# Mixture-of-experts stage of a two-layer trunk: expert groups taken in another order, with one weight semaphore per lane and a hand-over at each group's end

## The chip, the cores and the metric

One NeuronCore of a Trainium2 chip runs the whole program. The metric is the device time of one execution in microseconds (us); lower is better.

## The reference, cut to what matters

The program is one inference step of two identical layers on 640 tokens (128 context, 512 latent) of width 1024, in float32. Each layer has a mixer (three attention and state-space branches) and then a mixture of experts. Only the latter is touched:

```python
def moe_ffn(h, p):                       # t: 640 x 1024
    s = sigmoid(t @ p["w_router"])                       # 32 experts
    _, idx = top_k(s + p["b_router"], 4)
    ...                                  # gates: weight of each chosen expert
    hg = einsum("nd,edf->nef", t, p["w_e_gate"])         # 32 x 1024 x 128
    hu = einsum("nd,edf->nef", t, p["w_e_up"])           # 32 x 1024 x 128
    routed = einsum("nef,efd->nd", silu(hg) * hu * gates, p["w_e_down"])  # 32 x 128 x 1024
    shared = (silu(t @ p["w_s_gate"]) * (t @ p["w_s_up"])) @ p["w_s_down"]
    return routed + shared
```

Which experts a token goes to is known only when the router has run, so the kernel sorts tokens to experts on the chip.

## The kernel before

**Tiles and lanes.** `stage_tail` (L2007) computes the router, sorts, and runs the experts, once in each of the two layers. The 32 experts are ranked by how many tokens chose them (L2519 to L2522), the fullest first, and every four neighbours in rank make a group: group 0 holds the four fullest experts, group 7 the four emptiest. The four experts of a group are its lanes. A tile is 128 slots, 32 for each lane, and is worked on by 32x128 pieces of the TensorE array side by side. Two tiles are one turn of a loop (`UNROLL = 2`). A group takes as many turns as its fullest expert needs at 64 tokens a turn (`t_of`, L2523). The counts are only known on the chip: DVE writes for each group the number of turns up to its end into `m.words` (L2535, L2563), and each engine reads them into a register with `value_load` (`turns`, L2066). From the same numbers comes `begin` (L2537 to L2541), the first slot of each group.

**The tile loop.** TensorE's block is L2322 to L2338. For each tile: `up` (L2291, gate and up products, 8 k-steps x 4 lanes, each two instructions), `turn` of the next tile (L2279: eight transposes of gathered rows), `turn_hidden` (L2304), `down` (L2309). ScalarE and VectorE copy and multiply between these (L2390 to L2424, L2582 to L2609). GpSimd fetches the rows of a coming tile from `h_rows` by an indirect DMA (`gather`, L2129) and stores a finished tile's rows to `y_rows` by another (`scatter`, L2143); its queue holds them in the order gather(j), scatter(j-2), gather(j+1), scatter(j-1), so that a gather stands behind the scatter ahead of it.

**The weights.** A group's weights are four times gate, up and down, twelve transfers of 512 KB (6.29 MB). There are eight places for one expert's weights, so two groups fit: group s uses places 4 (s mod 2) to 4 (s mod 2) + 3 (`slots`, L2048 to L2050; they lie in the tensors `ring`, `hT` and `out_xn`). SyncE issues all transfers in its own order (L2112 to L2125): for group s it first reads the four expert numbers (`expert`, L2094), then waits until the `up` of all tiles of group s-2 is done (`tile_up`, L2119) and issues eight gate and up transfers (`load_up`), then waits for `tile_down` (L2123) and issues the four down transfers (`load_down`). TensorE waits for the eight before a group's loop (`up_full`, L2329) and for the four only ahead of the first `down` (`down_full`, L2336).

```python
            for s in range(GROUPS):
                last = turns(pe, s)
                pe.wait_ge(sem(f"up_full{s % 2}"), 2 * LANES * 16 * (s // 2 + 1))
                with pe.Fori(first, last) as i:
```

The groups are taken in the order 0 to 7. When all tiles are stored, `stage_combine` (L2612) adds up each token's rows.

Of the kernel before, what the change touches and what calls it, by code (L numbers as in the profile page):

```python
# [16 lines left out]
ALU = mybir.AluOpType  # L17
# [3 lines left out]
P = 128  # L21
# [134 lines left out]
def spread(ap, axis, n):  # L156

    ap = ap.unsqueeze(axis)
    shape = list(ap.shape)
    shape[axis] = n  # L160
    return ap.broadcast_to(shape)
# [79 lines left out]
class AdaJob:  # L241
# [20 lines left out]
    def load(self, eng, i):  # L262
        if i < len(self.which):
            a = self.which[i] * SEC
            eng.dma_start(self.slot[:, :].rearrange("p (k n) -> p k n", k=KT),
                          self.cx.w["w_ada"][self.L, :, a:a + SEC].rearrange("(p k) n -> p k n", k=KT)).then_inc(
                self.loaded, 16)
# [1737 lines left out]


def stage_tail(nc, cx, L, m, x):  # L2007

# [4 lines left out]
    with ExitStack() as st:  # L2013
        def sb(name, shape, dt=F32):
            return st.enter_context(nc.sbuf_tensor(f"{name}_{L}", shape, dt))
# [21 lines left out]
        small = sb("route_small", [P, 4, TILES])  # L2037
        cnt = sb("route_cnt", [P, 9, NE])
        ids = sb("route_ids", [P, 2])
# [26 lines left out]
        def turns(eng, s):  # L2066

            return eng.value_load(m.words[0:1, P + s:P + s + 1], min_val=s + 1, max_val=MAX_TURNS)
# [6 lines left out]
        def _(sp):  # L2075
# [17 lines left out]

            def expert(s, c):  # L2094
                r = LANES * s + c
                e = sp.value_load(m.words[0:1, r:r + 1], min_val=0, max_val=NE - 1)
                return sp.snap(L * NE + e)

            def load_up(s, c, le):
                up_to = slots[LANES * (s % 2) + c][0]  # L2100
                for i2, name in enumerate(("w_e_gate", "w_e_up")):
                    sp.dma_start(up_to[:, i2 * D:(i2 + 1) * D],
                                 w[name].rearrange("l e (p k) f -> (l e) p (k f)", k=KT)[bass.ds(le, 1)].rearrange(
                                     "o p n -> (o p) n")).then_inc(sem(f"up_full{s % 2}"), 16)

            def load_down(s, c, le):
                sp.dma_start(slots[LANES * (s % 2) + c][1], w["w_e_down"].rearrange("l e f d -> (l e) f d")[
                    bass.ds(le, 1)].rearrange("o p n -> (o p) n")).then_inc(sem(f"down_full{s % 2}"), 16)

            sp.wait_ge(sem("experts_known"), 1)  # L2110
            sp.wait_ge(sem("slots_free"), 1)
            for s in range(GROUPS):  # L2112
                which = [expert(s, c) for c in range(LANES)]
                if s == 1:
                    sp.wait_ge(sem("slots_free"), 2)
                    sp.wait_ge(sem("rows_stored"), 16 * TILES)
                if s >= 2:
                    passed = turns(sp, s - 2)
                    sp.wait_ge(sem("tile_up"), passed * UNROLL)  # L2119
                for c in range(LANES):  # L2120
                    load_up(s, c, which[c])
                if s >= 2:
                    sp.wait_ge(sem("tile_down"), passed * UNROLL)  # L2123
                for c in range(LANES):
                    load_down(s, c, which[c])  # L2125

# [49 lines left out]
        def _(pe):  # L2176
# [149 lines left out]
            first = 0  # L2326
            for s in range(GROUPS):
                last = turns(pe, s)
                pe.wait_ge(sem(f"up_full{s % 2}"), 2 * LANES * 16 * (s // 2 + 1))  # L2329
                with pe.Fori(first, last) as i:  # L2330
                    for n in range(UNROLL):
                        up(n, i, s)
                        turn(n + 1, i)
                        turn_hidden(n, i)
                        if n == 0:
                            pe.wait_ge(sem(f"down_full{s % 2}"), LANES * 16 * (s // 2 + 1))  # L2336
                        down(n, i, s)
                first = last  # L2338

        @block.scalar  # L2340
# [86 lines left out]
        def _(dve):  # L2427
# [82 lines left out]
            def whole(out, x, a, b):  # L2510
# [4 lines left out]

            n_of, key, rank, group, lane, t_of, lead, begin, tmp = (cnt[:, j, :] for j in range(9))
            wide = place.rearrange("p n s -> p (n s)")[:, 0:NE * NE].rearrange("p (a b) -> p a b", a=NE)
# [7 lines left out]
            whole(group, rank, 1.0 / LANES, -(LANES - 1.0) / (2 * LANES))  # L2525
            step(dve, dve.scalar_tensor_tensor(out=lane, in0=group, scalar=-float(LANES), in1=rank, op0=ALU.mult,
                                               op1=ALU.add))
            step(dve, dve.scalar_tensor_tensor(out=lead, in0=lane, scalar=0.0, in1=t_of, op0=ALU.is_equal,
                                               op1=ALU.mult))
            dve.scalar_tensor_tensor(out=pick[:, 0, 0, :], in0=rank, scalar=col, in1=iota[:, 0:NE], op0=ALU.is_equal,  # L2530
                                     op1=ALU.mult)
            step(dve, dve.scalar_tensor_tensor(out=pick[:, 0, 1, :], in0=group, scalar=col, in1=lead, op0=ALU.is_le,
                                               op1=ALU.mult))
            dve.tensor_reduce(ids[:, 0:1], pick[:, 0, 0, :], AX.X, ALU.add)
            dve.tensor_reduce(ids[:, 1:2], pick[:, 0, 1, :], AX.X, ALU.add).then_inc(sem("ids_ready"), 1)  # L2535

            step(dve, dve.tensor_tensor(wide, spread(group, 1, NE), spread(group, 2, NE), ALU.is_lt))  # L2537
            step(dve, dve.tensor_tensor(wide, wide, spread(lead, 1, NE), ALU.mult))
# [379 lines left out]
```

## Time and profile before

| What | us |
|---|---|
| median of 3 runs | 2886.92 |
| lowest and highest of them | 2870.25, 2888.87 |
| the profiled execution, device time | 2886.92 |
| its span in the trace | 2885.1 |
| TensorE busy in the span | 2504.8 (87%) |
| VectorE, ScalarE, GpSimd busy | 943.9, 598.6, 366.5 |

The span begins with the first and ends with the last instruction on the core; the device time of the same execution is 1.8 us more. Busy times are sums over the span, so an engine that is busy for 87% of it may still wait at one place. The tiles of the experts run from about 1193 to 1414 us in layer 0 and from about 2572 to 2821 us in layer 1. Line numbers of the profile are those of the kernel before.

### The profile page before, as it was taken

To read this page: it belongs to the slowest core of one execution; us is meant where nothing else is said; L and a number is where in the kernel's file an instruction comes from. 1 tells how busy PE (TensorE), PEld (TensorE's weight loads), DVE (VectorE), ACT (ScalarE), POOL (GpSimd) and SP (SyncE) were. 2 spreads that over 40 slices of the span, in tenths; PEclk is the share of its full clock that TensorE was granted. 3 is DMA by queue.
4 is the path that set the end of the run, shared out by engine and by line. 5 is a ranking of instruction groups with operands and counts; after the bars stand their busy time and mean duration, and the time that the engine had idled before them with its cause. 6 is when DMAs were issued, how large, how long until landed. Compare 5 with 4: busy or idle time off the path is not lost. (4 is left out here: it accounts for less than half of the span.)

```text
span 2885.1 us, 36073 instructions
## 1 busy us (share of the span) xinstructions
PE 2504.8 (87%) x13898; PEld 1503.4 (52%) x13898; DVE 943.9 (33%) x1837; ACT 598.6 (21%) x1392; POOL 366.5 (13%) x390
## 2 busy tenths in 40 slices
PE   4999989879999989788739998986999998979885
PEld 2446544456457645444325555545655864645442
DVE  1414312453016334322335142136410632332225
ACT  2221101430014012122142121025001401202221
POOL 0005100021002100133100250000300120013330
PEclk8999999899989999899869999989999899889998
DMA  8441044100542030677743101110032203064785
GB/s 312 145 151 37 30 164 176 37 1 30 200 140 48 30 115 37 260 284 287 283 147 101 62 30 49 57 66 1 30 124 96 51 30 114 37 252 159 279 327 187
DMA packets 170108, 357.95 MB, mean 124 GB/s; under 512 B 35076, under 2 KB 56684, under 8 KB 169972
## 3 DMA queue, kind: packets, MB, share of 16 engines
q1 hardware_dynamic: 129812, 267.70, 26.2%
q10 hardware_dynamic: 22176, 46.37, 4.6%
q0 software_dynamic: 17984, 42.01, 4.0%
q8 instruction: 92, 1.51, 0.2%
q14 instruction: 44, 0.36, 0.0%
HBM read 331.60 MB, written 47.48 MB: 131 GB/s over the span
## 5 line engine op out<-in xcount | busy, mean ns | idle before, releaser
L226 PE MATMUL ps<-hT,ring 128*128 128x512 f32 x896 | 411.2, 613 | 13.1 <-PEq L2822 11.9
L226 PEld LDWEIGHTS ps<-hT,ring 128*128 128x128 f32 x896 | 172.2, 197 | 228.9 <-issue 228.7
L2300 PE MATMUL ps<-ring,mixT 128*32 128x256 f32 x2688 | 223.3, 388 | 7.0 <-issue 7.0
L235 PE MATMUL ps<-ring,hT 128*128 128x512 f32 x480 | 212.2, 600 | 8.4 <-PEq L1182 7.4
L2300 PEld LDWEIGHTS ps<-ring,mixT 128*32 128x32 f32 x2688 | 126.2, 113 | 109.0 <-issue 48.5
L1220 POOL TENSOR_TENSOR mix_S<-ring 128x512 f32<-128x512 f32 x16 | 25.3, 1579 | 1169.6 <-POOLq L1357 606.1
L2184 PE MATMUL ps<-ring,mixT 128*128 128x512 f32 x320 | 142.9, 607 | 20.5 <-PEq L2822 20.5
L235 PEld LDWEIGHTS ps<-ring,hT 128*128 128x128 f32 x480 | 91.3, 192 | 122.4 <-issue 120.3
L1269 PE MATMUL ps<-late,ring 128*128 128x320 f32 x512 | 145.1, 442 | 5.6 <-PEq L1698 2.5
L2318 PE MATMUL ps<-ring,ex_hidT 128*32 128x512 f32 x768 | 123.1, 628 | 23.4 <-issue 11.6
L1269 PEld LDWEIGHTS ps<-late,ring 128*128 128x128 f32 x512 | 98.4, 193 | 50.3 <-issue 11.6
L228 PEld LDWEIGHTS ps<-hT,ring 128*128 128x128 f32 x896 | 108.8, 192 | 26.8 <-issue 26.8
L649 PE MATMUL ps<-hT,ring 128*128 128x512 f32 x256 | 112.7, 593 | 0.4 <-ACT ssm_dec L906 0.4
L2184 PEld LDWEIGHTS ps<-ring,mixT 128*128 128x128 f32 x320 | 61.8, 195 | 96.7 <-issue 96.7
L2287 PE MATMUL ps<-base,mixT 128*128 128x128 f32 x496 | 73.4, 295 | 42.1 <-DMA mixT<-h_rows,ex_index 42.1
L228 PE MATMUL ps<-hT,ring 128*128 128x128 f32 x896 | 109.1, 275 | 0.0
L1234 PE MATMUL ps<-mix_T,mix_S 128*128 128x320 f32 x384 | 106.0, 432 | 0.0
L2287 PEld LDWEIGHTS ps<-base,mixT 128*128 128x128 f32 x496 | 57.6, 149 | 68.6 <-DMA mixT<-h_rows,ex_index 48.0
L1234 PEld LDWEIGHTS ps<-mix_T,mix_S 128*128 128x128 f32 x384 | 73.0, 190 | 30.4
L2300 PE MATMUL ps<-hT,mixT 128*32 128x256 f32 x768 | 87.1, 379 | 0.0
L2300 PE MATMUL ps<-out_xn,mixT 128*32 128x256 f32 x384 | 86.8, 379 | 0.0
L2592 DVE TENSOR_TENSOR ex_hid<-ps,ex_silu 128x128 f32<-128x128 f32 x60 | 17.5, 292 | 191.0 <-ACT ex_silu L2401 191.0
(436 smaller groups left out, 3895.9 us busy)
## 6 DMA issues: line engine op xcount, KB each, us to landing
ring<-in_w_in SPq DMA_DIRECT2D x18, 2048.0 KB, 9.1
ring<-in_w_gate SPq DMA_DIRECT2D x12, 2048.0 KB, 9.7
ring<-in_w_e_down SPq DMA_DIRECT2D x48, 512.0 KB, 13.9
ring<-in_w_e_gate SPq DMA_DIRECT2D x40, 512.0 KB, 7.2
ring<-in_w_e_up SPq DMA_DIRECT2D x40, 512.0 KB, 8.0
co_yg<-y_rows SPq DMA_DIRECT2D x40, 512.0 KB, 6.8
mixT<-in_w_ada ACTq DMA_DIRECT2D x8, 2048.0 KB, 8.9
da_ada_w<-in_w_ada ACTq DMA_DIRECT2D x8, 2048.0 KB, 8.8
```

The lines of the kernel that those rows point to most:

```text
L226: pe.matmul(lat, wide[:, k, c], hT[:, k, CTX:TOK], start=(k == 0), stop=(k == kt_n - 1))
L228: last = pe.matmul(ctx, wide[:, k, c], hT[:, k, 0:CTX], start=(k == 0), stop=(k == kt_n - 1))
L235: last = pe.matmul(out, cx.hT[:, k, tok(t)], wide[:, k, :], start=(k == 0), stop=(k == KT - 1))
L649: ins = pe.matmul(ps[:, 6, :], wide[:, k, (m % 4) * P:(m % 4 + 1) * P], cx.hT[:, k, CTX:TOK], start=(k == 0), stop=(k == KT - 1))
L1220: pool.tensor_tensor(s1, a21, a22, ALU.add).then_inc(name("sums"), 1)
L1234: ins = pe.matmul(ps[:, bank(q, i), 0:HALF], left[:, k, :], right[:, k, :], start=(k == 0), stop=(k == KH - 1))
L1269: ins = pe.matmul(ps[:, BR + 2 * c + x, 0:HALF], wb[:, k, (2 * q + c) * P:(2 * q + c + 1) * P], cx.oT[:, k, half], start=(k == 0), stop=(k ...
L2184: ins = pe.matmul(ps[:, 2 * (t % 2) + n, :], cx.mixT[:, k, tok(t)], wide[n][:, k, :], start=(k == 0), stop=(k == KT - 1))
L2287: ins = pe.transpose(ps[:, k // 4, (k % 4) * P:(k % 4 + 1) * P], xg[:, b, k * P:(k + 1) * P], cx.ident)
L2300: ins = pe.matmul(ps[rows, 2 + b, 0:2 * P].rearrange("p (g f) -> p g f", g=2), xT[:, b, k, rows], ew[:, :, k, :], start=(k == 0), stop=(k ...
L2318: ins = pe.matmul(ps[rows, 4 + 2 * b + h, :], hidT[:, b, rows], slots[LANES * (s % 2) + c][1][:, h * SEC:(h + 1) * SEC], start=True, stop= ...
L2592: dve.tensor_tensor(hid[:, b, :], ps[:, 2 + b, P:2 * P], silu[:, b, :], ALU.mult).then_inc(sem("tile_hid"), 1)
```

## The change

The groups are taken in another order: place s of the sequence holds group s/2 where s is even, and group 7 - (s-1)/2 where s is odd, so the sequence is 0, 7, 1, 6, 2, 5, 3, 4. VectorE computes each expert's place `seq` = min(2 group, 15 - 2 group) and uses it where it used `group` for the turn counts and for `begin`. On SyncE the eight `up_full` and four `down_full` transfers become, lane by lane, one read of the expert number, gate, up and down, all on a semaphore of that lane. SyncE waits for `group_done` in place of `tile_up` and `tile_down`. TensorE waits for all twelve transfers ahead of the group's loop, reads the turn count after these waits, and after the loop waits for its own last `down` and then raises `group_done`.

```diff
+def group_at(s):
+    return s // 2 if s % 2 == 0 else GROUPS - 1 - s // 2
...
-            def expert(s, c):
-                r = LANES * s + c
+            def load(s, c):
+                up_to, down_to = slots[LANES * (s % 2) + c]
+                full = sem(f"weights_full{LANES * (s % 2) + c}")
+                r = LANES * group_at(s) + c
                 e = sp.value_load(m.words[0:1, r:r + 1], min_val=0, max_val=NE - 1)
-                return sp.snap(L * NE + e)
-
-            def load_up(s, c, le):
-                up_to = slots[LANES * (s % 2) + c][0]
+                le = sp.snap(L * NE + e)
                 for i2, name in enumerate(("w_e_gate", "w_e_up")):
...
-                                     "o p n -> (o p) n")).then_inc(sem(f"up_full{s % 2}"), 16)
-
-            def load_down(s, c, le):
-                sp.dma_start(slots[LANES * (s % 2) + c][1], w["w_e_down"].rearrange("l e f d -> (l e) f d")[
-                    bass.ds(le, 1)].rearrange("o p n -> (o p) n")).then_inc(sem(f"down_full{s % 2}"), 16)
+                                     "o p n -> (o p) n")).then_inc(full, 16)
+                sp.dma_start(down_to, w["w_e_down"].rearrange("l e f d -> (l e) f d")[bass.ds(le, 1)].rearrange(
+                    "o p n -> (o p) n")).then_inc(full, 16)
...
             for s in range(GROUPS):
-                which = [expert(s, c) for c in range(LANES)]
                 if s == 1:
                     sp.wait_ge(sem("slots_free"), 2)
                     sp.wait_ge(sem("rows_stored"), 16 * TILES)
                 if s >= 2:
-                    passed = turns(sp, s - 2)
-                    sp.wait_ge(sem("tile_up"), passed * UNROLL)
+                    sp.wait_ge(sem("group_done"), s - 1)
                 for c in range(LANES):
-                    load_up(s, c, which[c])
-                if s >= 2:
-                    sp.wait_ge(sem("tile_down"), passed * UNROLL)
-                for c in range(LANES):
-                    load_down(s, c, which[c])
+                    load(s, c)
...
             for s in range(GROUPS):
+                for c in range(LANES):
+                    pe.wait_ge(sem(f"weights_full{LANES * (s % 2) + c}"), 48 * (s // 2 + 1))
                 last = turns(pe, s)
-                pe.wait_ge(sem(f"up_full{s % 2}"), 2 * LANES * 16 * (s // 2 + 1))
                 with pe.Fori(first, last) as i:
                     for n in range(UNROLL):
                         up(n, i, s)
                         turn(n + 1, i)
                         turn_hidden(n, i)
-                        if n == 0:
-                            pe.wait_ge(sem(f"down_full{s % 2}"), LANES * 16 * (s // 2 + 1))
                         down(n, i, s)
                 first = last
+                pe.wait_ge(sem("tile_down"), last * UNROLL)
+                pe.sem_inc(sem("group_done"), 1)
...
-            step(dve, dve.scalar_tensor_tensor(out=lane, in0=group, scalar=-float(LANES), in1=rank, ...
+            dve.scalar_tensor_tensor(out=lane, in0=group, scalar=-float(LANES), in1=rank, op0=ALU.mult, op1=ALU.add)
+            dve.tensor_scalar(seq, group, -2.0, 2.0 * GROUPS - 1.0, ALU.mult, ALU.add)
+            step(dve, dve.tensor_scalar(tmp, group, 2.0, None, ALU.mult))
+            step(dve, dve.tensor_tensor(seq, seq, tmp, ALU.min))
...
-            step(dve, dve.scalar_tensor_tensor(out=pick[:, 0, 1, :], in0=group, scalar=col, in1=lead, op0=ALU.is_le,
+            step(dve, dve.scalar_tensor_tensor(out=pick[:, 0, 1, :], in0=seq, scalar=col, in1=lead, op0=ALU.is_le,
...
-            step(dve, dve.tensor_tensor(wide, spread(group, 1, NE), spread(group, 2, NE), ALU.is_lt))
+            step(dve, dve.tensor_tensor(wide, spread(seq, 1, NE), spread(seq, 2, NE), ALU.is_lt))
```

(`step` is an instruction whose result VectorE waits for before its next one.)

Here is SyncE's queue before, for the third group of a layer (s = 2). `expert_words` is `m.words`; L2096 reads an expert's number, L2068 the turn count, and the wait for `tile_up` hangs between L2119 and the first L2102.

```order
L2096 TENSOR_LOAD expert_words
L2096 ISA x2
L2068 TENSOR_LOAD expert_words
L2068 ISA x2
L2119 REGISTER_ALU
L2102 ISA
L2102 DMA ring<-in_w_e_gate 128x1024
L2102 DMA ring<-in_w_e_up 128x1024
```

Three more such pairs follow, and then the four down transfers.

And the same place of SyncE's queue in the changed kernel (the wait for `group_done` hangs ahead of the first row), for the first lane and the start of the second.

```order
L2104 TENSOR_LOAD expert_words
L2104 ISA x2
L2107 ISA
L2107 DMA ring<-in_w_e_gate 128x1024
L2107 DMA ring<-in_w_e_up 128x1024
L2110 DMA ring<-in_w_e_down 128x1024
L2104 TENSOR_LOAD expert_words
L2104 ISA x2
```

The four reads of expert numbers, which stood ahead of the wait, now stand behind it, one ahead of each lane's three transfers.

On TensorE, this is the place between the first two groups of layer 0 before. A name in the brackets is that of the first semaphore of the program that had the same number: `c_padded_0` on the loop's branch is `up_full1`.

```order
L2318 MATMUL ps<-ring,ex_hidT 32x512 [waits h0_loaded_0,c_in_0,gs_ctx_mm_0]
L2318 MATMUL ps<-ring,ex_hidT 32x512 x7
L2330 REGISTER_ALU
L2330 COMPARE_AND_BRANCH
L2068 TENSOR_LOAD expert_words
L2068 ISA x2
L2330 UNCONDITIONAL_BRANCH [waits c_padded_0]
L2330 ISA
```

And in the changed kernel, where `gs_lat_out_0` is `tile_down` and the four other names are the lanes' `weights_full`.

```order
L2328 COMPARE_AND_BRANCH
L2335 REGISTER_ALU
L2073 TENSOR_LOAD expert_words [waits gs_lat_out_0,mods_known_0,xn_ready_0,xnT_ready_0,h_lat_ready_0]
L2073 ISA x2
L2328 UNCONDITIONAL_BRANCH
L2328 ISA
```

The read of the turn count had nothing to wait for and now stands behind five waits, one of them on TensorE's own last matmul.

## Rows read from the trace of the kernel before

**Rows 1.** The page: span, and two of the costliest groups of instructions.

```profile
span 2885.1 us, 36073 instructions
L2287 PE MATMUL ps<-base,mixT 128*128 128x128 f32 x496 | 73.4, 295 | 42.1 <-DMA mixT<-h_rows,ex_index 42.1
L2592 DVE TENSOR_TENSOR ex_hid<-ps,ex_silu 128x128 f32<-128x128 f32 x60 | 17.5, 292 | 191.0 <-ACT ex_silu L2401 191.0
```

**Rows 2.** Timeline of SyncE's queue (start, duration): a group's first weight transfer, both layers.

```profile
1236.18 0.33 SPq L2102 DMA_DIRECT2D ring<-in_w_e_gate  x1
...
1362.06 0.33 SPq L2102 DMA_DIRECT2D ring<-in_w_e_gate  x1
...
1379.48 0.33 SPq L2102 DMA_DIRECT2D ring<-in_w_e_gate  x1
...
2642.11 0.33 SPq L2102 DMA_DIRECT2D ring<-in_w_e_gate  x1
...
2769.71 0.34 SPq L2102 DMA_DIRECT2D ring<-in_w_e_gate  x1
```

**Rows 3.** Timeline of VectorE, layer 0: the one L2592 of a tile.

```profile
1222.22 0.29 DVE L2592 TENSOR_TENSOR ex_hid<-ps,ex_silu 128x128 f32<-128x128 f32 x1 [2.98 <-ACT ex_silu L2401]
...
1236.02 0.29 DVE L2592 TENSOR_TENSOR ex_hid<-ps,ex_silu 128x128 f32<-128x128 f32 x1 [2.97 <-ACT ex_silu L2401]
...
1379.66 0.29 DVE L2592 TENSOR_TENSOR ex_hid<-ps,ex_silu 128x128 f32<-128x128 f32 x1 [2.98 <-ACT ex_silu L2401]
...
1410.59 0.29 DVE L2592 TENSOR_TENSOR ex_hid<-ps,ex_silu 128x128 f32<-128x128 f32 x1 [2.98 <-ACT ex_silu L2401]
```

**Rows 4.** Weight transfers by tensor: durations ns, first to last start, us to landing.

```profile
L2102 SPq DMA_DIRECT2D ring<-in_w_e_up x4: 378/388/434, 1362.5 to 1365.7; - x4
DMA to landing us min/median/max: 4.7/8.2/13.2
...
L2107 SPq DMA_DIRECT2D ring<-in_w_e_down x4: 387/399/412, 1366.2 to 1367.7; - x4
DMA to landing us min/median/max: 12.4/13.6/17.6
...
L2107 SPq DMA_DIRECT2D ring<-in_w_e_down x4: 381/404/447, 2646.6 to 2648.1; - x4
DMA to landing us min/median/max: 13.0/14.1/18.2
...
2737.97 0.33 SPq L2102 DMA_DIRECT2D ring<-in_w_e_gate  x1
...
L2107 SPq DMA_DIRECT2D ring<-in_w_e_down x2: 510/551/592, 2742.8 to 2744.5; - x2
DMA to landing us min/median/max: 11.3/12.5/14.0
```

**Rows 5.** Timeline of layer 0: the first group's start, and the tile behind it.

```profile
1191.68 0.28 DVE L2473 TENSOR_TENSOR shared_hidden<-ps,route_silu 128x128 f32<-128x128 f32 x1
1193.29 5.94 PE L2300 MATMUL ps<-ring,mixT 128*32 128x256 f32 x64 [3.60 <-issue]
...
1200.78 1.92 PE L2318 MATMUL ps<-ring,ex_hidT 128*32 128x512 f32 x16 [0.41 <-issue]
...
1202.49 3.66 PE L2300 MATMUL ps<-ring,mixT 128*32 128x256 f32 x64
```

**Rows 6.** Timeline of layer 0: what SyncE's queue waited for twice.

```profile
1165.65 0.41 DVE L2563 CAST expert_words<-ps 1x256 int32<-1x256 f32 x1
...
1168.82 0.37 SPq L2102 DMA_DIRECT2D ring<-in_w_e_gate  x1
...
1182.85 1.95 PE L228 MATMUL ps<-hT,ring 128*128 128x128 f32 x16
...
1185.21 0.33 SPq L2102 DMA_DIRECT2D ring<-in_w_e_gate  x1
```

**Rows 7.** Windows of 2 us: engines' busy time, then granted clock, DMA share, GB/s.

```profile
1194.00:1196.00 2.00, 2.00 (x24) 1.08 (x20) 0.00 (x0) 0.00 (x0) 0.00 (x0) 0.50 1.03 418
```

More of the change, by code:

```diff
@@ L2037, in stage_tail @@
         small = sb("route_small", [P, 4, TILES])
-        cnt = sb("route_cnt", [P, 9, NE])
+        cnt = sb("route_cnt", [P, 10, NE])
         ids = sb("route_ids", [P, 2])
@@ L2514, in whole @@
                 step(dve, dve.tensor_scalar(out, out, -EVEN, None, ALU.add))
-            n_of, key, rank, group, lane, t_of, lead, begin, tmp = (cnt[:, j, :] for j in range(9))
+            n_of, key, rank, group, lane, seq, t_of, lead, begin, tmp = (cnt[:, j, :] for j in range(10))
             wide = place.rearrange("p n s -> p (n s)")[:, 0:NE * NE].rearrange("p (a b) -> p a b", a=NE)
@@ L2525, in _ @@
             whole(group, rank, 1.0 / LANES, -(LANES - 1.0) / (2 * LANES))
-            step(dve, dve.scalar_tensor_tensor(out=lane, in0=group, scalar=-float(LANES), in1=rank, op0=ALU.mult,
-                                               op1=ALU.add))
+            dve.scalar_tensor_tensor(out=lane, in0=group, scalar=-float(LANES), in1=rank, op0=ALU.mult, op1=ALU.add)
+            dve.tensor_scalar(seq, group, -2.0, 2.0 * GROUPS - 1.0, ALU.mult, ALU.add)
+            step(dve, dve.tensor_scalar(tmp, group, 2.0, None, ALU.mult))
+            step(dve, dve.tensor_tensor(seq, seq, tmp, ALU.min))
             step(dve, dve.scalar_tensor_tensor(out=lead, in0=lane, scalar=0.0, in1=t_of, op0=ALU.is_equal,
```

## The prediction

> **What bounds the kernel now.** I read the page first: it gives a span of 2885.1 us and, for the 60 tiles of the experts, one L2592 each [rows 1]. Then the timeline of VectorE, where that instruction beats once per tile. In the middle of the first group two tiles take 1236.02 - 1222.22 = 13.80 us [rows 3]. This is a turn that waits for nothing, and TensorE fills it: 3.66 for the ups, 1.92 for the downs [rows 5], the transposes between. TensorE's instruction order bounds the stage as long as rows and weights are there in time.
>
> Then SyncE's queue. The first weight transfer of group s is issued when the ups of group s-2 end, so the distance between two of them is the length of one group [rows 2]. From 1236.18 to 1362.06 there are four groups of 31.5 us, in layer 1 from 2642.11 to 2769.71 four of 31.9: two turns (27.6) and 4.1 on average. From 1362.06 to 1379.48 one group takes 17.4 us, and the two after it 1410.59 - 1379.66 = 30.9 together [rows 3]: three groups of one turn, 16.1 each. So layer 0 has groups of 3, 2, 2, 2, 2, 1, 1, 1 turns (14 turns, 28 tiles), and layer 1 the same with 5 turns in the first: the 32 tiles that are left of 60. I call the groups of one turn light.
>
> What are the 4.1 and the 2.3 us? The page says that TensorE's transposes waited 42.1 us for gathered rows [rows 1]: those gathers travel while a weight load fills the DMA engines. In the granted-clock view DMA is full (share 1.03) and moves 418 GB/s [rows 7]. Weights never hold TensorE up, and the light groups show how near that is: the load issued at 1362.06 has its last up transfer landed 1365.7 + 13.2 - 1362.06 = 16.8 us later and its last down 1367.7 + 17.6 - 1362.06 = 23.2 us later [rows 2, 4]. The group beside it takes 17.4 us. The ups come just in time, and the downs have the further time until the first `down`.
>
> **The change, part by part.** The turns stay 14 and 16, and so do all transfers. The sequence of turns becomes 3 (or 5), 1, 2, 1, 2, 1, 2, 2. There are still only two sets of places, so the load for place s travels while place s-1 computes. Three times per layer a load now travels beside a light group and the next group cannot begin without all of it, the downs too. This is the main term. Take E, the end of the last down of a heavy group:
>
> SyncE wakes 0.4 us after TensorE's work ends: 1182.85 + 1.95 = 1184.80, first transfer 1185.21 [rows 6]. Behind the wait there is now one read of an expert number ahead of the first transfer. Four of them fit between 1166.06 and 1168.82 [rows 6], so one is at most 0.7; I take 0.65. The other three stand between transfers, while the DMA engines already have a lane's work, and cost nothing. Without that cover they are 2 us per load.
>
> From first issue to the last landing: 23.2 us above, 2648.1 + 18.2 - 2642.11 = 24.2 in another group, and 2744.5 + 14.0 - 2737.97 = 20.5 in the fastest [rows 2, 4]. Three to four tiles are gathered and stored beside those; beside a light group and TensorE's wait it is nearer two or three. I take 22.5, with both ends for the range.
>
> TensorE restarts: before its first group the last thing it waited for ended at 1191.96 and the first up began at 1193.29 [rows 5], 1.3 us, with the read of the turn count behind the wait as it is now.
>
> E to the next up is then 0.4 + 0.65 + 22.5 + 1.3 = 24.9 us. Now the light group starts 0.2 us ahead of E, since the ups overlap the end of the downs (1200.78 + 1.92 against 1202.49 [rows 5]), and lasts 16.1: 15.9. The difference is 9.0 us, six times: **+54.0**. The light group's own restart, its gathers and SyncE's later issue lie inside the 24.9. They end at about E + 17, so TensorE stands still for some 8 us.
>
> After such a pause the clock is down. The first group's ups, after pauses of this kind, took 5.94 us at a granted clock of 0.50 (1.2 GHz) against 3.66 at full speed [rows 5, 7]: 2.3 us, six times: **+13.7**. I add all of it; the light groups' 16.1 holds shorter pauses already, so zero is its other end.
>
> The load for a light group starts moving at about E + 24, is issued earlier, and lands near E + 46, while the heavy group runs until E + 24.9 + 31.7 = E + 56.6: hidden. It slows gathers as today, so heavy groups keep their 4.1. They may keep less, as TensorE's pause lets two gathers get ahead: down to nothing, -24.6 for six groups. The last heavy group has no load beside it and loses its 4.1: **-8.2** for two layers. Between the last two groups the weights are there, and only the drain stays: 1.3 and the lost overlap of 0.2, twice: **+3.0**. The wait for TensorE's own last `down` holds up what stands behind it in its queue, the next ups; nobody else waits for them but ScalarE and VectorE of the same tile.
>
> VectorE's chain to `place` has one more waited step (two new, one no longer waited) and one more unwaited, and TensorE waits at its end. The small conversion of L2563 takes 0.41 [rows 6], an upper bound for such a step; 0.4 per layer, **+0.8** (0 to 1.6).
>
> Sum: 54.0 + 13.7 - 8.2 + 3.0 + 0.8 = +63.3 us. The profiled execution took 2886.92 us, which is also the median of the runs: 2886.9 + 63.3 = **2950 us**, +2.2%. What a measurement of this kernel can tell from no change is about 1%, 29 us.
>
> Ends: a landing of 20.5 gives -12, of 24.2 gives +10; the clock 0 gives -13.7; heavy groups at half their 4.1 give -12; restarts of 2 us at eight places +6; a clock that stays down twice as long +14. They will not all go one way: 2914 to 2980.
>
> The page "DMA: Bandwidth & Descriptors" of the Trainium skill, section "Where 436 GB/s comes from", says that for transfers between HBM and SBUF the HBM side binds at about 358 GB/s per core. This trace does not agree: it moves 418 GB/s in the window of rows 7, and the measurement decides. By the page's figure the landing would stretch to 22.5 x 418 / 358 = 26.3 us, an estimate, and the sum to +86.
>
> **The rivals.** First, the load gets through within the light group, and the change costs nothing. 6.29 MB at 418 GB/s are 15.0 us, if gathers and scatters gave way. Then E to the next up is 0.4 + 0.65 + 15.0 + 1.3 = 17.4, +1.5 each, no pause long enough to lower the clock, and 9.0 - 8.2 + 3.0 + 0.8 = +5: 2892 us. If heavy groups lost their 4.1 too, 2867, which is still within 1%. It decides where the landing falls below 17 us with the clock term (6 x 3.5 + 13.7 - 4.4 = 30) or below 19 us without. For it: TensorE's wait stops the gathers. Against it: they stop only after E + 17, and no load of the eight that run beside gathers was faster than 20.5.
> The same page, section "Issuing engines are not separate DMA queues", says that transfers of SyncE and GpSimd run on the same 16 DMA engines and interleave. By that rule gathers do not give way, which speaks against this rival; the landings of 20.5 to 24.2 agree.
>
> Second, the clock costs more. If a whole tile runs at half speed after each pause, it loses 3.66 + 1.92 + about 1.3 for the transposes, 6.9 instead of 2.3: +28, 2978 us. For it: six long pauses that were not there. Against: in the first group only the ups were slow, the downs took 1.92 again [rows 5].
>
> Third, the queue binds both ways: the load of a light group lands after the heavy group beside it. Two loads need 45 us, a pair of groups 56.6, so it would need landings of 28 us: some +40 more, 2990.
>
> Fourth, the change does not do what it says, and the sequence stays 0 to 7. Then two light groups of a layer have a load beside them, (9.0 + 2.3) x 2, and five other places drain, 1.5 x 5: 30.1 per layer, +61 with VectorE's part, 2948 us. The total could not tell this from the forecast; the places of the gaps could. By the same sum the new order is worth nothing, and the cost lies in the later issue and in the wait for all twelve transfers.
>
> **How the numbers follow.** Forecast as worked out: 75%. No cost: 10%, with another 2% for something beyond it that makes it faster by over 1%. Clock: 10%. Queue: 1%. Other order: 2%. The forecast is 2950; the range 2914 to 2980 leaves out the first rival, the third and the tail of the second. Slower by over 1% gathers all but the first rival and a rest of the forecast: 88%; within 1%: 10%; faster: 2%.
>
> **What would show it.** In the changed profile: VectorE's beat per tile still 6.9 us inside a group; three gaps per layer of some 16 us between the last beat of a light group and the first of the heavy group behind it, at places 2, 4 and 6; TensorE's first ups after them at a granted clock near 0.5; SyncE's first transfer 1 us after a heavy group's last down and the last landing 20 to 24 us behind it; the last group without gather waits. The forecast is wrong if those gaps are under 10 us, or if TensorE waits at other places (at a light group's start for its weights, or on gathers for more than today).

## The result, and the profile after

The changed kernel takes 2926.3 us in the median (2920.8 to 2931.9, 4 runs) and the kernel before 2881.8 us beside it: the ratio is 1.0165, with a 95% interval from 1.0127 to 1.0203. It is slower by 44.5 us. The forecast was 2950, in a range from 2914 to 2980.

The page of the changed kernel answers to [rows 1]. L2592 is the same instruction as before; the transposes of gathered rows moved from L2287 to L2284, and L2297 are the ups.

```profile
span 2922.0 us, 36075 instructions
L2297 PE MATMUL ps<-ring,mixT 128*32 128x256 f32 x2880 | 234.3, 407 | 73.4 <-issue 73.4
L2592 DVE TENSOR_TENSOR ex_hid<-ps,ex_silu 128x128 f32<-128x128 f32 x60 | 17.5, 291 | 271.4 <-ACT ex_silu L2399 271.4
L2284 PE MATMUL ps<-base,mixT 128*128 128x128 f32 x496 | 68.6, 282 | 14.6 <-DMA mixT<-h_rows,ex_index 14.6
```

Two things stand in it. TensorE now waits 73.4 us ahead of ups (7.0 us before), and the wait of the transposes for gathered rows fell from 42.1 us to 14.6.

I measure the stage by its beat, from the first L2592 of a layer to the last. That was 211.0 us in layer 0 and 239.9 in layer 1. It is now 1421.41 - 1190.05 = 231.4 and 2854.08 - 2592.69 = 261.4, together 41.9 us more: nearly the whole of the difference of the medians. Each stage length comes from the one profiled execution of a kernel, and the rest of the program differs by up to some 16 us between these executions, so stage and median need not agree to the microsecond. This is VectorE's timeline of the changed kernel, from the first group's last tile (1226.62) through a light group and a heavy one, the answer to [rows 3].

```profile
1226.62 0.29 DVE L2592 TENSOR_TENSOR ex_hid<-ps,ex_silu 128x128 f32<-128x128 f32 x1 [2.98 <-ACT ex_silu L2399]
...
1235.13 0.29 DVE L2592 TENSOR_TENSOR ex_hid<-ps,ex_silu 128x128 f32<-128x128 f32 x1 [4.70 <-ACT ex_silu L2399]
...
1242.02 0.29 DVE L2592 TENSOR_TENSOR ex_hid<-ps,ex_silu 128x128 f32<-128x128 f32 x1 [2.98 <-ACT ex_silu L2399]
...
1261.61 0.29 DVE L2592 TENSOR_TENSOR ex_hid<-ps,ex_silu 128x128 f32<-128x128 f32 x1 [14.24 <-ACT ex_silu L2399]
...
1282.25 0.29 DVE L2592 TENSOR_TENSOR ex_hid<-ps,ex_silu 128x128 f32<-128x128 f32 x1 [2.98 <-ACT ex_silu L2399]
...
1290.71 0.29 DVE L2592 TENSOR_TENSOR ex_hid<-ps,ex_silu 128x128 f32<-128x128 f32 x1 [4.66 <-ACT ex_silu L2399]
```

The beat across the end of a heavy group is 8.5 in place of 6.9: the drain, that is TensorE's wait for its own last down, 1.6 us. The beat behind a light group is 19.6 here (six of them, 18.4 to 20.8): the wait for the weights. And the heavy group between 1261.61 and 1282.25 has three beats of 6.88: not one gather came late.

Where the 19.6 come from is seen in SyncE's queue and on TensorE. The answers to [rows 2, 4, 5] are three views. SyncE's timeline has the first transfer for place 2:

```profile
1230.54 0.34 SPq L2107 DMA_DIRECT2D ring<-in_w_e_gate  x1
```

The view of the tensor `in_w_e_down` from 1230 to 1239 has its four down transfers, with their time to landing:

```profile
L2110 SPq DMA_DIRECT2D ring<-in_w_e_down x4: 332/385/396, 1231.4 to 1238.0; - x4
...
DMA to landing us min/median/max: 6.7/12.1/16.1
```

TensorE's timeline has the end of the heavy group, the start of the light group and the start of the next heavy one:

```profile
1227.75 1.92 PE L2315 MATMUL ps<-ring,ex_hidT 128*32 128x512 f32 x16 [0.37 <-ACT ex_hidT L2404]
1231.10 0.38 PE L2297 MATMUL ps<-ring,mixT 128*32 128x256 f32 x1 [1.43 <-issue]
...
1255.22 6.01 PE L2297 MATMUL ps<-ring,mixT 128*32 128x256 f32 x64 [8.62 <-issue]
```

The heavy group's last down ends at E = 1227.75 + 1.92 = 1229.67. SyncE issues 0.87 us later. The last down transfer lands at 1238.0 + 16.1 = 1254.1, 23.6 us after the first issue. The next up starts 1.1 us behind that, 25.5 us after E, and the 64 instructions of the ups take 6.01 us in place of 3.66. TensorE stood still for 8.62 us. At the six places of this kind the pause is 7.3 to 10.8 us, and the ups behind it take 4.9 to 6.4 us, 5.6 on average. The windows of the changed kernel show the clock and the DMA engines in this pause and in the heavy group behind it (granted clock, DMA share and GB/s are the last three columns, as in [rows 7]).

```profile
1250.00:1252.00 2.00, 0.00 (x0) 0.00 (x0) 0.00 (x0) 0.00 (x0) 1.04 (x1) 0.50 1.03 422
...
1258.00:1260.00 2.00, 2.00 (x26) 1.00 (x20) 0.00 (x0) 0.00 (x0) 0.00 (x0) 0.50 1.03 410
1260.00:1262.00 2.00, 2.00 (x32) 1.34 (x25) 0.29 (x1) 0.28 (x1) 0.00 (x0) 0.99 1.03 412
...
1266.00:1268.00 2.00, 2.00 (x40) 1.02 (x32) 0.00 (x0) 0.00 (x0) 1.19 (x2) 1.00 1.04 424
...
1272.00:1274.00 2.00, 2.00 (x44) 1.22 (x40) 0.30 (x1) 0.20 (x1) 0.60 (x2) 1.00 0.20 82
```

The load for place 3 was issued in the pause too, from 1247.48 on. Until 1254.1 it shared DMA with the end of the load for place 2; its own last transfer landed by 1271.0, about when the heavy group's third tile began. By 1272 DMA is down to 0.20. GpSimd fetched the rows of a coming tile once in the pause, and then not again until this load was nearly over:

```profile
1250.74 1.04 POOL L2136 DMA_INDIRECT mixT<-h_rows,ex_index  x1 [0.85 <-POOL ex_index L2131]
...
1268.89 1.04 POOL L2136 DMA_INDIRECT mixT<-h_rows,ex_index  x1 [0.85 <-POOL ex_index L2131]
```

So no gather set out while the load ran beside the heavy group's first two tiles.

### The profile page after: what moved, and what is told of

Its sections match the earlier page's. It is cut to its first block and busy times, and to the rows that moved or that the text cites. A ratio compares the mean times of both kernels' runs of the same rounds, so it can differ in the third digit from the quotient of the medians.

```text
span 2922.0 us, 36075 instructions
## 1 busy us (share of the span) xinstructions
PE 2506.1 (86%) x13898; PEld 1488.6 (51%) x13898; DVE 944.7 (32%) x1843; ACT 598.7 (20%) x1392; POOL 366.8 (13%) x390
## 5 line engine op out<-in xcount | busy, mean ns | idle before, releaser
L2297 PE MATMUL ps<-ring,mixT 128*32 128x256 f32 x2880 | 234.3, 407 | 73.4 <-issue 73.4
L226 PEld LDWEIGHTS ps<-hT,ring 128*128 128x128 f32 x896 | 172.8, 198 | 231.1 <-issue 230.8
L2297 PEld LDWEIGHTS ps<-ring,mixT 128*32 128x32 f32 x2880 | 124.5, 118 | 191.6 <-issue 129.1
L2315 PE MATMUL ps<-ring,ex_hidT 128*32 128x512 f32 x800 | 117.1, 603 | 22.0 <-ACT ex_hidT L2404 22.0
L228 PEld LDWEIGHTS ps<-hT,ring 128*128 128x128 f32 x896 | 108.8, 192 | 26.8 <-issue 26.8
L2592 DVE TENSOR_TENSOR ex_hid<-ps,ex_silu 128x128 f32<-128x128 f32 x60 | 17.5, 291 | 271.4 <-ACT ex_silu L2399 271.4
L2284 PE MATMUL ps<-base,mixT 128*128 128x128 f32 x496 | 68.6, 282 | 14.6 <-DMA mixT<-h_rows,ex_index 14.6
L649 PEld LDWEIGHTS ps<-hT,ring 128*128 128x128 f32 x256 | 48.4, 191 | 58.9 <-issue 58.8
L2609 DVE COPY out_gpost<-ps 128x512 f32<-128x512 f32 x60 | 41.5, 692 | 108.9 <-PE ps L2315 108.9
L2284 PEld LDWEIGHTS ps<-base,mixT 128*128 128x128 f32 x496 | 53.9, 142 | 40.1 <-issue 25.8
```

The source lines that it names most:

```text
L226: pe.matmul(lat, wide[:, k, c], hT[:, k, CTX:TOK], start=(k == 0), stop=(k == kt_n - 1))
L228: last = pe.matmul(ctx, wide[:, k, c], hT[:, k, 0:CTX], start=(k == 0), stop=(k == kt_n - 1))
L649: ins = pe.matmul(ps[:, 6, :], wide[:, k, (m % 4) * P:(m % 4 + 1) * P], cx.hT[:, k, CTX:TOK], start=(k == 0), stop=(k == KT - 1))
L2284: ins = pe.transpose(ps[:, k // 4, (k % 4) * P:(k % 4 + 1) * P], xg[:, b, k * P:(k + 1) * P], cx.ident)
L2297: ins = pe.matmul(ps[rows, 2 + b, 0:2 * P].rearrange("p (g f) -> p g f", g=2), xT[:, b, k, rows], ew[:, :, k, :], start=(k == 0), stop=(k ...
L2315: ins = pe.matmul(ps[rows, 4 + 2 * b + h, :], hidT[:, b, rows], slots[LANES * (s % 2) + c][1][:, h * SEC:(h + 1) * SEC], start=True, stop= ...
```

## The experiments

The theory was that the hand-over costs the time: the load is issued after the last down, awaited whole, and drained for. The rival was the sequence: a light group between heavy ones leaves each load one turn to travel. Ten kernels ran. Their stage lengths (first to last L2592, layer 0 and layer 1) and ratios to the kernel before:

| Kernel | stage us | median us | ratio, 95% interval |
|---|---|---|---|
| before | 211.0, 239.9 | 2882 | |
| changed | 231.4, 261.4 | 2926 | 1.0165 (1.0127 to 1.0203) |
| e1: changed, old sequence | 216.4, 244.1 | 2893 | 1.0052 (1.0030 to 1.0073) |
| e2: before, new sequence | 209.4, 234.0 | 2876 | 0.9979 (0.9963 to 0.9996) |
| e3: changed, early issue | 223.3, 250.3 | 2900 | 1.0066 (1.0041 to 1.0091) |
| e4: changed, ups awaited first | 226.2, 252.6 | 2905 | 1.0099 (1.0062 to 1.0135) |
| e5: changed, TensorE kept busy | 231.2, 258.9 | 2914 | 1.0097 (1.0061 to 1.0133) |
| e6: changed, no drain | 229.3, 257.2 | 2915 | 1.0111 (1.0081 to 1.0140) |
| e7: e2, all weights awaited | 219.1, 243.3 | 2891 | 1.0026 (1.0007 to 1.0045) |
| e8: e2, gathers early | 203.2, 228.0 | 2856 | 0.9909 (0.9881 to 0.9938) |
| e9: before, gathers early | 195.2, 221.3 | 2843 | 0.9854 (0.9790 to 0.9918) |
| e10: gathers early, third sequence | 197.6, 224.3 | 2852 | 0.9880 (0.9823 to 0.9937) |

**e1, the new hand-over with the old sequence.**

```diff
 def group_at(s):
-    return s // 2 if s % 2 == 0 else GROUPS - 1 - s // 2
+    return s
...
-            dve.tensor_scalar(seq, group, -2.0, 2.0 * GROUPS - 1.0, ALU.mult, ALU.add)
-            step(dve, dve.tensor_scalar(tmp, group, 2.0, None, ALU.mult))
+            dve.tensor_scalar(seq, group, 1.0, 0.0, ALU.mult, ALU.add)
+            step(dve, dve.tensor_scalar(tmp, group, 1.0, None, ALU.mult))
```

> The changed kernel with the groups in their old sequence 0 to 7 (seq = group, same number of instructions); the hand-over and the wait for all twelve transfers are the new ones. Length of the expert stage from the first to the last L2592 of a layer: before 211.0 and 239.9 us, changed 231.4 and 261.4. Theory 'hand-over' (the loss comes from issuing the load after the last down and awaiting all of it; the sequence is worth nothing): two light groups per layer have a load beside them (12.1 us each, as the changed kernel shows), five other places drain (1.6 each), so +32 per layer if heavy groups keep their gather waits of 4.1 us (243 and 272, total about 2946), and about +16 (227 and 256, total about 2914) if those vanish whenever the load is issued later. Rival 'sequence' (the loss comes from the light groups between heavy ones, where a load has only one turn to travel): near before, under 218 and 247, total under 2895.

Measured: 216.4 and 244.1, 2893 us. These are the figures of the rival 'sequence' (under 218 and 247, total under 2895); the hand-over theory missed, as 227 and 256 was its lower pair. VectorE's beat shows why. These are the light groups of places 5, 6 and 7 in layer 0, with their 19.7 once only (the drains give the 8.5 between groups):

```profile
1363.35 0.29 DVE L2592 TENSOR_TENSOR ex_hid<-ps,ex_silu 128x128 f32<-128x128 f32 x1 [4.65 <-ACT ex_silu L2399]
1370.24 0.29 DVE L2592 TENSOR_TENSOR ex_hid<-ps,ex_silu 128x128 f32<-128x128 f32 x1 [2.98 <-ACT ex_silu L2399]
1389.92 0.29 DVE L2592 TENSOR_TENSOR ex_hid<-ps,ex_silu 128x128 f32<-128x128 f32 x1 [14.94 <-ACT ex_silu L2399]
1396.80 0.29 DVE L2592 TENSOR_TENSOR ex_hid<-ps,ex_silu 128x128 f32<-128x128 f32 x1 [2.98 <-ACT ex_silu L2399]
1405.32 0.29 DVE L2592 TENSOR_TENSOR ex_hid<-ps,ex_silu 128x128 f32<-128x128 f32 x1 [4.71 <-ACT ex_silu L2399]
```

The load for place 7 is issued when place 5 ends, and travels through the long pause ahead of place 6; when the light group of place 6 is done it is there. Two light groups with a load beside them, one behind the other, cost one pause; three that are apart cost three. And the page of e1 has 22.7 us of waits for gathers in place of 42.1: heavy groups whose load is issued later wait less for rows, though they don't stop waiting. Apart from the drains, the eight heavy groups of two turns have 1.3 to 2.7 us of waits in e1, 1.7 on average, in place of the 4.1.

**e2, the new sequence with the old hand-over.** The kernel before with `group_at` in SyncE's read of the expert numbers, and VectorE's `seq` (the last three parts of the change's diff); nothing else.

> The kernel before with the new sequence 0,7,1,6,2,5,3,4 alone; transfers, waits and semaphores as before. Hand-over theory: last up lands about 17 us after an issue 3 us ahead of the last down's end, so a light group of 14 to 16 us just covers it: stage lengths 211 and 240 within 4 us, total 2870 to 2895. Rival sequence: as slow as the changed kernel, about 231 and 261, total about 2926.

Measured: 209.4 and 234.0, 7.5 us shorter together, ratio 0.9979. The rival (231 and 261) is excluded, and the total is where the hand-over theory had it; but layer 1 is 6 us below its 240, outside its 4 us. With e1 this leaves neither theory as it was put: the new sequence alone costs nothing, and the new hand-over with the old sequence costs little. So the sequence is worth -7.5 us of stage under the old hand-over and (231.4 + 261.4) - (216.4 + 244.1) = +32.3 under the new one, and the hand-over costs 9.6 us with the old sequence and 49.4 with the new one. Neither part has a price of its own; the loss needs both.

**e3, the old issue in the changed kernel.**

```diff
             for s in range(GROUPS):
+                which = [expert(s, c) for c in range(LANES)]
...
                 if s >= 2:
-                    sp.wait_ge(sem("group_done"), s - 1)
+                    passed = turns(sp, s - 2)
+                    sp.wait_ge(sem("tile_up"), passed * UNROLL)
+                for c in range(LANES):
+                    load_up(s, c, which[c])
+                if s >= 2:
+                    sp.wait_ge(sem("tile_down"), passed * UNROLL)
                 for c in range(LANES):
-                    load(s, c)
+                    load_down(s, c, which[c])
```

> The changed kernel with the old issue rule on SyncE: expert numbers read ahead, gate and up issued when tile_up says so, down when tile_down says so, on the lanes' semaphores; TensorE still waits for all twelve and drains. Hand-over theory: the load starts about 3.9 us sooner at each of the six light groups, everything else stays: stage lengths shorter by about 12 per layer (219 and 249), total about 2902. Rival sequence: no change, 231 and 261, since the load is bound by its travel beside one turn and not by its issue. If the gather waits of the heavy groups hang on a late issue, up to 4 us per heavy group come back and eat the gain.

Measured: 223.3 and 250.3, 2900 us. The beats behind the light groups fell from 19.7 on average to 15.8 to 17.5. The issue of the load is on the path; with it 3 to 4 us sooner, the two stages are 19.2 us shorter together, somewhat less than the 12 per layer that were expected. (The order of the transfers within a load changed as well, but TensorE awaits all twelve in both kernels.)

**e4, the downs awaited later, the issue still late.**

```diff
-                for c in range(LANES):
-                    pe.wait_ge(sem(f"weights_full{LANES * (s % 2) + c}"), 48 * (s // 2 + 1))
+                pe.wait_ge(sem(f"up_full{s % 2}"), 2 * LANES * 16 * (s // 2 + 1))
...
                         turn_hidden(n, i)
+                        if n == 0:
+                            pe.wait_ge(sem(f"down_full{s % 2}"), LANES * 16 * (s // 2 + 1))
                         down(n, i, s)
```

On SyncE the four reads, eight gate and up transfers and four down transfers follow `group_done` in this order.

> The changed kernel with its late issue (group_done) but the old split: all gate and up transfers first on up_full, then the downs on down_full, and TensorE waits for the downs only ahead of the group's first down. The four reads of expert numbers stand ahead of the first transfer, 2 us later than in the changed kernel. Hand-over theory: last up lands about 17 us after the first issue at E + 3, next up at E + 21 in place of E + 25.5 (E: end of the heavy group's last down): about 13 us less per layer, 218 and 248, total about 2900. Rival sequence: 231 and 261.

Measured: 226.2 and 252.6, 2905 us. The gaps fell as expected (14.6 to 17.0), but the gain was half of what was forecast: in each heavy group behind a pause one beat grew from 6.9 to between 7.9 and 8.7. TensorE's timeline shows that it waits for rows there:

```profile
1278.36 1.09 PE L2289 MATMUL ps<-base,mixT 128*128 128x128 f32 x8 [1.72 <-DMA mixT<-h_rows,ex_index]
```

The shorter pause gives some of the gather waits back.

**e5, the clock.**

```diff
                 pe.sem_inc(sem("group_done"), 1)
+                if s in (1, 3, 5):
+                    for _ in range(30):
+                        pe.matmul(ps[:, 2, 3 * P:4 * P], cx.ident, cx.ones, start=True, stop=True)
```

> The changed kernel, and behind group_done of places 1, 3 and 5 TensorE multiplies 30 times identity by ones into unused columns of a PSUM bank (work that the reference does not have), some 7 us that lie in the pause for the weights. It prices the clock: if the ups behind the pause (6.0 us against 3.66) are slow only because TensorE stood still, they take 3.7 again, each gap falls from 19.7 to about 17.4, stage lengths 224.5 and 254.5, total about 2912. If the slow ups come from the DMA traffic or from elsewhere, the gaps stay at 19.7 and the total at 2926.

Measured: 231.2 and 258.9, 2914 us, and not the 224.5 and 254.5 that were expected of the clock. The total does not decide it, since the pauses themselves varied here (beats of 16.3 to 22.4). The ups do. This is TensorE's timeline of e5 in both layers. The filling work (L2339, 60 instructions for the 30 products) takes 6.94 us ahead of each of these ups and is shown twice; the number in the brackets is the time that was still left idle:

```profile
1314.06 6.94 PE L2339 MATMUL ps<-base 128*128 128x128 f32 x60 [0.18 <-PE ps L2315]
1324.88 6.31 PE L2297 MATMUL ps<-ring,mixT 128*32 128x256 f32 x64 [3.88 <-issue]
...
1380.38 3.66 PE L2297 MATMUL ps<-ring,mixT 128*32 128x256 f32 x64 [1.15 <-issue]
...
2681.57 6.94 PE L2339 MATMUL ps<-base 128*128 128x128 f32 x60 [0.18 <-PE ps L2315]
...
2689.53 3.66 PE L2297 MATMUL ps<-ring,mixT 128*32 128x256 f32 x64 [1.02 <-issue]
...
2746.06 5.70 PE L2297 MATMUL ps<-ring,mixT 128*32 128x256 f32 x64 [5.33 <-issue]
...
2801.85 5.12 PE L2297 MATMUL ps<-ring,mixT 128*32 128x256 f32 x64 [3.24 <-issue]
```

The windows of e5 show the clock at the end of the pause with 1.02 us left, and of that with 3.24 us left:

```profile
2690.00:2692.00 2.00, 2.00 (x44) 1.48 (x40) 0.00 (x0) 0.00 (x0) 0.00 (x0) 1.00 1.03 412
...
2802.00:2804.00 2.00, 2.00 (x23) 1.00 (x22) 0.00 (x0) 0.00 (x0) 0.00 (x0) 0.50 1.03 416
```

At two places the filling reached to within 1.15 us of the next ups, and at a third, the first of layer 0, right up to them: these three took 3.66 us, with a granted clock of 1.00 in the window shown and DMA as busy as in the other case. Where 3.2 us or more were left, the ups took 5.1 to 6.3. So the slow ups come from TensorE's standing still and not from the DMA traffic. In the changed kernel they cost 1.3 to 2.8 us each, 1.9 on average.

**e6, no drain.**

```diff
-                pe.wait_ge(sem("tile_down"), last * UNROLL)
-                pe.sem_inc(sem("group_done"), 1)
...
+                which = [expert(s, c) for c in range(LANES)]
...
-                    sp.wait_ge(sem("group_done"), s - 1)
+                    passed = turns(sp, s - 2)
+                    sp.wait_ge(sem("tile_down"), passed * UNROLL)
```

> The changed kernel without TensorE's wait for its own last down: SyncE waits for tile_down against the turn count itself and reads the expert numbers ahead of that wait; TensorE still waits for all twelve transfers. Hand-over theory: the drain is 1.6 us at places 0/1, 2/3, 4/5 and 6/7, of which the first three are inside the 25.5 us to the next up and give nothing; the read that left the path gives 0.7 at three places: 1.6 + 2 = about 4 per layer, 228 and 258, total about 2918. If the drain costs more than its own 1.6 (by shifting the whole chain at each place), up to 8 per layer.

Measured: 229.3 and 257.2, 2 and 4 us less, as expected. The beats of 8.5 are 6.9 again, and the beats behind the light groups are 20.2 to 21.3 in place of 18.4 to 20.8. Three of four drains per layer were inside the wait for the weights.

**e7, e2 with all twelve transfers awaited ahead of the loop.**

```diff
                 pe.wait_ge(sem(f"up_full{s % 2}"), 2 * LANES * 16 * (s // 2 + 1))
+                pe.wait_ge(sem(f"down_full{s % 2}"), LANES * 16 * (s // 2 + 1))
...
-                        if n == 0:
-                            pe.wait_ge(sem(f"down_full{s % 2}"), LANES * 16 * (s // 2 + 1))
```

> Order-only kernel (e2: 209.4 and 234.0, 2876) with one edit: TensorE waits for the four downs ahead of the group's loop, with the eight others. No drain, issue as early as before. Hand-over theory: the last down lands 23.5 us after an issue 2.9 us ahead of the heavy group's end, so the next up comes at E + 21 with a cold clock: three beats of 15 to 16 us in place of 8 to 10 per layer, and the heavy groups behind the pause lose their gather waits: about 220 and 245, total about 2897. If waiting for the downs too is free (they were nearly there) it stays at 209 and 234.

Measured: 219.1 and 243.3, 2891 us, as expected. A wait that moves by a few instructions costs 19.0 us of stage. With e3 this splits the 49.4 us between e2 and the changed kernel into three steps: awaiting all, 19.0; the drain, the lanes' semaphores and the turn count read behind the waits, together 473.6 - 462.4 = 11.2; the late issue with its reads, 19.2. The sizes hold for this order of the steps and come from one execution each. The medians, each as its distance from the kernel before beside it, give 14, 10 and 27. And taken out of the changed kernel, the drain with the four reads gave 6.3 us of stage and 11 us of median (e6), so a step has no price of its own here either.

**e8 and e9, the gathers.** In e8 they are early with the new sequence, in e9 with the old one. The loop issues gather(m+3) ahead of scatter(m), where it issued gather(m+2). The table gets one column more and the last wait for `xg_ready0` counts one gather more, for the one gather more at the end.

```diff
-TABLE = UNROLL * MAX_TURNS + 2
+TABLE = UNROLL * MAX_TURNS + 3
...
             gather(1)
+            gather(2)
             with pool.Fori(0, count) as i:
-                for n in range(2, UNROLL + 2):
+                for n in range(3, UNROLL + 3):
                     gather(n, i)
-                    scatter(n - 2, i)
+                    scatter(n - 3, i)
```

> Order-only kernel with GpSimd's queue turned round: gather(m+3) ahead of scatter(m) in place of gather(m+2), so a gather is issued as soon as its buffer is free, some 5 us sooner. Theory of the gather waits: a gather needs up to 9 us beside a weight load and has about 7.5 us now, so nothing but its late issue makes TensorE wait; then the waits of 16 to 20 us per layer go, stage lengths about 195 and 219, total about 2846. Rival: the DMA engines are the limit (weights, gathers and scatters share 418 GB/s), the waits move to the weights and the stage stays within 4 us of 209 and 234.

> The kernel before with the early gather alone (old sequence, old hand-over). The order-only kernel with early gathers gave 203.2 and 228.0, with three places per layer that now wait for gate and up weights (4 to 7 us each). Here only two light groups per layer have a load beside them, one behind the other, so their two loads (about 17 + 21 us of travel) stand against two turns of 13.8: theory 'sequence counts again': about 10 to 14 us of waits per layer, 198 to 202 and 225 to 229, total about 2850. Rival: with gathers out of the way the sequence is free: within 1 us of 203 and 228, total 2856.

Measured: e8 203.2 and 228.0, 2856 us; e9 195.2 and 221.3, 2843 us. In e8 half of what was expected came: about 6 us per layer, between the theory (195 and 219) and the rival (209 and 234), since waits for weights took the place of part of the gather waits. e9 came out 3 to 4 us per layer better than its theory's lower figures. GpSimd's timeline shows what moved. In the kernel before, a gather starts 2.1 us behind the scatter:

```profile
1241.13 1.04 POOL L2151 DMA_INDIRECT y_rows<-out_gpost,ex_goal  x1 [0.88 <-POOL ex_goal L2148]
...
1243.22 1.04 POOL L2139 DMA_INDIRECT mixT<-h_rows,ex_index  x1 [0.85 <-POOL ex_index L2134]
```

In e9 it starts 3.2 us ahead of it:

```profile
1246.79 1.04 POOL L2139 DMA_INDIRECT mixT<-h_rows,ex_index  x1 [0.85 <-POOL ex_index L2134]
...
1250.04 1.03 POOL L2151 DMA_INDIRECT y_rows<-out_gpost,ex_goal  x1 [0.88 <-POOL ex_goal L2148]
```

And e9's page, against 42.1 us in [rows 1]:

```profile
L2288 PE MATMUL ps<-base,mixT 128*128 128x128 f32 x496 | 69.2, 284 | 5.8 <-DMA mixT<-h_rows,ex_index 5.8
```

Against the scatter the gather is 5.3 us sooner, and that was nearly all that the gathers lacked. In e8 a gather still takes 7.4 us to land in the median, the same as in e2; it is only issued sooner. In e9 every group of two turns beside a load now takes 27.5 to 27.6 us. What is left is the weights behind light groups, two long beats per layer:

```profile
1362.32 0.29 DVE L2593 TENSOR_TENSOR ex_hid<-ps,ex_silu 128x128 f32<-128x128 f32 x1 [3.16 <-ACT ex_silu L2402]
1373.29 0.29 DVE L2593 TENSOR_TENSOR ex_hid<-ps,ex_silu 128x128 f32<-128x128 f32 x1 [2.98 <-ACT ex_silu L2402]
1384.89 0.29 DVE L2593 TENSOR_TENSOR ex_hid<-ps,ex_silu 128x128 f32<-128x128 f32 x1 [7.80 <-ACT ex_silu L2402]
```

With the gather waits gone the new sequence costs 14.7 us (e8 against e9) where it gained 7.5: the next group waits for weights behind three light groups in place of two.

**e10, a third sequence:** 0, 1, 7, 2, 6, 3, 4, 5 with early gathers, so that one light group is last and the two others are apart. Against e8 (VectorE's working of `seq` changes with it, by three more waited steps):

```diff
-    return s // 2 if s % 2 == 0 else GROUPS - 1 - s // 2
+    return (0, 1, 7, 2, 6, 3, 4, 5)[s]
```

> Early gathers, old hand-over, and the sequence 0,1,7,2,6,3,4,5 (turns 3,2,1,2,1,2,2,1 in layer 0): two light groups with a load beside them, apart from each other, and one at the end where there is nothing to load. Three more waited steps on VectorE, +0.6 us per layer. If each light group with a load beside it costs its 5 us and nothing else waits: 203 - 5 = 198 and 223, total about 2848. If it is the sum of bytes that binds, as before 203 and 228.

Measured: 197.6 and 224.3, 2852 us. It has two waits for weights per layer, as expected (8.3 and 12.3 in a row, then 11.4, in layer 0), and is 5.6 and 3.7 us better than e8, as the theory had it (198 and 223), but not better than e9, where the two stand one behind the other. e9 is the fastest kernel of the study, by its stage and by its median; the runs of e9 (2838 to 2856) and of e10 (2850 to 2853) overlap.

## Why the prediction was right, and where it was not

**What bounds the kernel** held: the turns counted from the beat, gather waits beside loads, and weights that are just in time behind light groups. e9 shows that the gather waits were the whole excess of the heavy groups.

**The main term** was +54.0 for six stretches and +13.7 for the clock. From the last beat of a heavy group to the first of the next heavy one the six stretches are 35.0, 35.0, 33.8, 34.9, 35.5 and 36.2 us, 35.1 on average, against 16.1 + 6.9 = 23.0 before: +12.1 each, +72 in place of +67.7. Its parts: wake and read 0.87 (forecast 1.05), landing 24.0 on average over the six loads, 23.1 to 25.2 (forecast 22.5), restart 1.1 (1.3), ups 5.6 on average against 3.66 (1.9 more, forecast 2.3: the 5.94 of one row was taken for all). The landing was put too short; I had argued that fewer tiles travel beside it, and it took as long as any.

**The heavy groups** are the step that failed. The sum let those with a load beside them keep their 4.1 us. They lost all of it: three beats of 6.88 in every heavy group of both layers behind a pause. That is 6 x 4.1 = 24.6 us, which the prediction gave as the far end and then halved in its list of ends. Its reason was there too, that the pause lets gathers get ahead, and the timeline of GpSimd above bears it out. But the runs show two causes, and each takes away most of the waits alone. In e7 the load is issued as early as before, and behind its pauses the heavy groups' beats are 6.9 to 7.2. In e1 there is no pause ahead of the heavy groups, and the later issue with the drain already takes their waits from 4.1 to 1.7 on average; why a later load leaves the gathers more room was not tested. e4 is between: with a shorter pause 1.0 to 1.8 us of waits come back.

The forecast rise was 63.3 and the measured one 44.5. That the difference is only 18.8 is in part luck: the heavy groups were 24.6 too dear, and the main term was 4.7 too cheap.

**The rest:** the last heavy group without gather waits (-8.2) and the drain at the last boundary (8.5 - 6.9 = 1.6, twice: 3.2 against 3.0) came out. VectorE's 0.8 was not measured apart. With the measured sizes: 72.4 - 24.6 - 8.2 + 3.2 + 0.8 = 43.6, against 44.5 in the medians; without the 0.8, which lies ahead of the stage, 42.8 against 41.9.

**The rivals.** The first (the load gets through) is excluded by the landings, the second (a whole tile at half speed) by the beats of 6.88 behind the slow ups, the third by the absence of any wait ahead of a light group beyond the drain. The fourth (the sequence not the new one) is excluded by the beats, where light groups stand between heavy ones. But the claim beside it was wrong: the old sequence with the new hand-over was put at 2948 us and the new order at nothing, and e1 took 2893. The working counted two pauses per layer where the second load travels in the first's pause, so that one is left, and kept the 4.1 us in heavy groups that lost most of it.

## What to carry to other kernels

With two sets of buffers, price a load against what runs beside it, from the event that frees its place to the landing of the last byte that is awaited; a place freed by the last use and a wait for the whole set are each cheap while the group beside is long and dear when it is short. Two parts of a change that each look harmless (here -7.5 us and +9.6) can cost far more together (+41.9), so undo them one at a time. And look for the instruction that stands ahead of a transfer in its queue without being needed by it: the gathers stood behind a scatter, and issuing each one scatter sooner was worth 1.5% of the kernel (0.8 to 2.1%).

## What the runs showed of the hardware

DMA moved 402 to 426 GB/s in each of the eleven windows from 1246 to 1268 us of the changed kernel, nearly all of it weights (422, 410, 412 and 424 in the windows above). A load of twelve transfers (6.29 MB) took 23.1 to 25.2 us from its first issue to its last landing at the six places. TensorE's granted clock was 0.50 at the end of a pause of 8.62 us and in the ups behind it until 1260, and 0.99 in the window from 1260 on. In e5 it was 0.50 as well behind only 3.24 us of idle time that followed 6.94 us of matmuls, and 1.00 behind 1.02 us.
